# Two-block transformer kernel: the first block's output product of four tiles split into a pass over five row tiles and a pass over three

**Profiler page.** How to read it: one execution, slowest core, us unless ns; L and a number is a source line. 1 busy time by engine, 2 the same in 40 slices (tenths; PEclk the granted TensorE clock), 3 DMA queues, 4 the chain that set the end, 5 groups by cost and what they waited for, 6 DMA issues and landing times.

```text
span 2769.2 us, 36817 instructions
## 1 busy us (share of the span) xinstructions
PE 2666.7 (96%) x14748; PEld 2135.3 (77%) x14748; DVE 1855.3 (67%) x3088; ACT 1153.6 (42%) x1900; POOL 696.7 (25%) x514
## 2 busy tenths in 40 slices
PE   6999999999999998999999999999999999999997
PEld 5877677888878776787887888776787788777776
DVE  7789668876677775877467868745546548644544
ACT  3243644333242454443224464344434564444432
POOL 0000046998800003365550031000100122000100
PEclk9999999999999998999999999999999999999999
DMA  8443033554432112344442534231223322222322
GB/s 275 123 145 105 30 122 130 168 182 159 153 113 69 60 60 71 121 152 140 149 131 88 179 105 151 84 96 32 91 64 108 96 65 83 88 81 68 94 66 77
DMA packets 281115, 302.58 MB, mean 109 GB/s; under 512 B 9969, under 2 KB 263025, under 8 KB 280945
## 3 DMA queue, kind: packets, MB, share of 16 engines
q1 hardware_dynamic: 267568, 250.21, 29.0%
q0 software_dynamic: 13088, 49.55, 5.4%
q10 hardware_dynamic: 288, 0.47, 0.1%
HBM read 289.97 MB, written 2.10 MB: 105 GB/s over the span
## 4 chain that ended last, share of the span: by engine, by line
PE 85%; DVE 9%; ACT 4%; issue 1%; DMA 1%; SPq 0%; DVEq 0%; ACTq 0%
PE ps L573 82%; PE ps L786 2%; DVE wl L1420 1%; DVE hl L1426 1%; DVE adaacc L1426 1%; DMA raw<-in_w_in 1%; DVE ca L1426 1%; ACT wh L944 1%; DVE recat L1725 0%; ACT hh L944 0%; ACT recat L944 0%; DVE rawt L1426 0%; ACT att_p L944 0%; DVE uv L1426 0%; DMA stage<-in_w_ada 0%
## 5 line engine op out<-in xcount | busy, mean ns | idle before, releaser
L573 PE MATMUL ps<-hh,wh 128*128 128x512 f32 x2208 | 887.4, 402 | 18.8 <-DVE wl L1420 10.7
L573 PE MATMUL ps<-hh,wl 128*128 128x512 f32 x2208 | 864.0, 391 | 0.0
L573 PE MATMUL ps<-hl,wh 128*128 128x512 f32 x2208 | 862.9, 391 | 0.0
L1420 DVE TENSOR_TENSOR wl<-raw,wh 128x2048 fp32r<-128x2048 f32 (+3 forms) x234 | 478.1, 2052 | 143.6 <-ACT wh L944 143.3
L573 PEld LDWEIGHTS ps<-hh,wh 128*128 128x128 f32 x2208 | 414.7, 188 | 133.6 <-issue 40.0
L573 PEld LDWEIGHTS ps<-hh,wl 128*128 128x128 f32 x2208 | 414.9, 188 | 91.2
L573 PEld LDWEIGHTS ps<-hl,wh 128*128 128x128 f32 x2208 | 415.6, 188 | 79.6
L944 ACT ACTIVATE wh<-raw 128x2048 fp32r<-128x2048 f32 (+3 forms) x234 | 370.1, 1592 | 223.4 <-PE ps L573 196.2
L573 PE MATMUL ps<-fh,wh 128*128 128x512 f32 x432 | 172.1, 398 | 2.5 <-DVE wl L1420 2.5
L573 PE MATMUL ps<-fh,wl 128*128 128x512 f32 x432 | 169.0, 391 | 0.0
L573 PE MATMUL ps<-fl,wh 128*128 128x512 f32 x432 | 168.9, 391 | 0.0
(11 more groups left out here) (304 smaller groups left out, 4199.3 us busy)
## 6 DMA issues: line engine op xcount, KB each, us to landing
raw<-in_w_in SPq DMA_DIRECT2D x75, 1024.0 KB, 5.3
raw<-in_w_up SPq DMA_DIRECT2D x46, 1024.0 KB, 5.1
strewn<-in_w_ada POOLq DMA_DIRECT2D x80, 512.0 KB, 4.1
raw<-in_w_ada SPq DMA_DIRECT2D x24, 1024.0 KB, 5.3
raw<-in_w_in SPq DMA_DIRECT2D x44, 512.0 KB, 5.1
raw<-in_w_out SPq DMA_DIRECT2D x16, 1024.0 KB, 5.1
raw<-in_w_down SPq DMA_DIRECT2D x16, 1024.0 KB, 5.2
stage<-in_w_ada SPq DMA_DIRECT2D x8, 1024.0 KB, 11.7
```

What stands on the lines that cost most here:

```text
L573: return e.matmul(o, a, b, start=start, stop=stop, skip_group_check=True)
L1420: return e.tensor_tensor(o, a, b, op)
```

**Timings so far.**

| what | value |
|---|---|
| median of 3 runs | 2777.92 us |
| all runs | 2777.92, 4207.18, 2770.64 us |
| span of the profiled execution | 2769.2 us |
| mean granted TensorE clock in it | 0.981 |
| PE busy | 2666.7 us (96%) |
| VectorE busy | 1855.3 us (67%) |
| ScalarE busy | 1153.6 us (42%) |
| PE's share of the chain that ended last | 85% |
| all matmuls hh x wh of 512 columns | 2208, mean 402 ns |

**Computes.**

```python
def _token_mixers(h, w_in, conv_w, conv_b, ln_w, ln_b, lb_fwd, lb_bwd, rec_norm_w, w_out):
    proj = h @ w_in.astype(h.dtype)
    ...
    a = jax.nn.silu(_layernorm(a, ln_w, ln_b))            # 256 features: row tiles 0, 1
    ...
    att = _mixture_of_dilated_attention(...)              # 384 features: row tiles 2, 3, 4
    ...
    rec = (o_r * jax.nn.silu(g_rec.astype(f32)))          # 384 features: row tiles 5, 6, 7
    mixed = jnp.concatenate([a, att, rec], axis=-1)
    return mixed @ w_out.astype(h.dtype)

def first_block(x, c, w_ada, ...):
    for l in range(DEPTH):
        h = _rmsnorm(x, norm1_w[l]) * (1.0 + sc1) + sh1
        x = x + g1 * _token_mixers(h, w_in[l], ...)
        h = _rmsnorm(x, norm2_w[l]) * (1.0 + sc2) + sh2
        x = x + g2 * _conv_ffn(h, w_up[l], conv_f_w[l], w_down[l])
    return _rmsnorm(x, final_norm_w)
```

**Patch.** The first block's output product of output tiles 0 to 3 is done in two passes, in both layers. The first pass (`outa`) sums row tiles 5, 2, 0, 1 and 6, is put among the mains of `weave` behind the last projection, may start when these five row tiles are ready, and is added to x by VectorE. The second pass (`outb`) sums row tiles 3, 7 and 4 after `weave`, and is added to x by a second instruction per tile. The row tiles become five side lists and one list each for the others, in place of one list in a fixed order. The weights of the four tiles come as three chunks in place of two: 5 rows x 256 columns twice, and 3 rows x 512 columns. Tiles 4 to 7 are done as before.

```diff
+    "outa": (("DVE", 0.75, True),),
...
+OUT_ROWS = ((5, 2), (0, 1), (6,))
+OUT_REST = (3, 7, 4)
+OUT_AHEAD = 4
...
+    def out_ahead(l, o, j, part):
+        tag = ("o1", l)
+        b = begun(("outa", l, o), part[0])
+        for kk in OUT_ROWS[part[0]]:
+            x, at_ = (0, kk) if kk < 3 else (1, kk - 5)
+            m = out_row(j, tag, b, x, at_, kk, 128 * (o % 2), kk == OUT_ROWS[0][0], kk == OUT_ROWS[-1][-1])
+        if part[0] + 1 == part[1]:
+            m.then_inc(*up("pe_tile", ("main", ("outa", l, o)), ("w_used", j), ("h_used", tag)))
+
+    def out_rest(l, os, j):
+        tag = ("o1", l)
+        banks_ = [take("main", (tag, o)) for o in os]
+        for kk in OUT_REST:
+            x, at_ = (1, 0) if kk == 7 else (0, kk - 3)
+            for b, o in zip(banks_, os):
+                m = out_row(j, tag, b, x, at_, kk, 128 * o, kk == OUT_REST[0], kk == OUT_REST[-1])
...
+    def out_ahead(l, o, j):
+        if o == 0:
+            mods(1, l, 2)
+        add_to_x(("outa", l, o), ("outa", l), o, M.mod1, 48 * l + 16)
+
+    def out_rest(l, os, j):
+        for o in os:
+            go.wait_ge(*at("x", ("outa", l), o))
+            add_to_x((("o1", l), o), ("m2", l), o, M.mod1, 48 * l + 16)
...
-    rows = [(("row", ("o1", l), k), [after, ("g", l, 2)]) for k, after in
-            ((5, ("g", l, 0)), (2, ("s3", "1", l, 0, 3)), (6, ("g", l, 1)), (3, ("s3", "1", l, 1, 3)), (0, ("ln4", l)),
-             (1, ("ln4", l)), (4, ("s3", "1", l, 2, 3)), (7, ("rn", l, 2)))]
-    o.weave(mains, rec, scores, att, conv, rows, done=done, behind=BEHIND if l else 0.0)
+    rows = [[(("row", ("o1", l), k), [after, ("g", l, 2)])] for k, after in
+            ((5, ("g", l, 0)), (2, ("s3", "1", l, 0, 3)), (0, ("ln4", l)), (1, ("ln4", l)), (6, ("g", l, 1)),
+             (3, ("s3", "1", l, 1, 3)), (7, ("rn", l, 2)), (4, ("s3", "1", l, 2, 3)))]
+    needs = [("row", ("o1", l), k) for ks in OUT_ROWS for k in ks]
+    for x in range(OUT_AHEAD):
+        mains.append((([("outa", l, x)], len(OUT_ROWS), None if x % 2 else ("outa", l, x // 2), needs))
+    o.weave(mains, rec, scores, att, conv, *rows, done=done, behind=BEHIND if l else 0.0)
     order_out(o, 1, l)
...
-        for c in range(4):
+        for c in range(2):
+            add(("outa", l, c), (T["w_out"], l, 0, 3, 256 * c, 256), (T["w_out"], l, 5, 2, 256 * c, 256))
+        add(("outb", l), (T["w_out"], l, 3, 2, 0, 512), (T["w_out"], l, 7, 1, 0, 512))
+        for c in range(2, 4):
             add(("out", 1, l, c), (T["w_out"], l, 0, KD, 256 * c, 256))
```

More of the change, by code:

```diff
@@ L318, in side_banks @@
     return 1 if unit[0] in ("adasum", "s2", "s3", "ts", "c3", "ln1", "ln2") else 0
-IN_MAIN_BANK = ("z", "q", "iv", "g", "qk", "a", "cqk", "v2", "rope", "bv", "gate", "mg", "br", "iw", "bvt")
+IN_MAIN_BANK = ("outa", "z", "q", "iv", "g", "qk", "a", "cqk", "v2", "rope", "bv", "gate", "mg", "br", "iw", "bvt")
 AHEAD = 0.0
@@ L807, in out, with out_row @@
         features(j, tag, *[((tag, o), 0, 128 * (o % 2), 128) for o in os])
+    def out_row(j, tag, b, x, at_, kk, c0, start, stop):
+        go.wait_ge(*at("hl", tag, kk))
+        go.wait_ge(*at("wl", j))
+        return thrice(b[:, :], chunk(j, x), at_, c0, 128, M.hh[:, kk, :], M.hl[:, kk, :], start, stop)
+    def out_ahead(l, o, j, part):
[13 more added lines that the diff above has]
+                m = out_row(j, tag, b, x, at_, kk, 128 * o, kk == OUT_REST[0], kk == OUT_REST[-1])
+                if kk == OUT_REST[-1]:
+                    m.then_inc(*up("pe_tile", ("main", (tag, o)), ("w_used", j), ("h_used", tag)))
     def up_gate(l, ch, j):
@@ L921, in tensor_program @@
     tiles = {"z": z, "q": q, "iv": iv, "g": g, "qk": qk, "a": a, "cqk": cqk, "v2": v2, "rope": rope, "bv": bv, "gate": gate,
-             "mg": merge_gate, "br": branch}
-    parts = {"early": early, "adasum": adasum, "adaq": ada_quick, "adaqp": ada_quick, "sq": square, "sqf": first_square, "rd": rec_diagonal, "rl": rec_level, "ro": rec_out, "rn": rec_norm,
+             "mg": merge_gate, "br": branch, "outa": out_ahead}
+    parts = {"outb": out_rest, "early": early, "adasum": adasum, "adaq": ada_quick, "adaqp": ada_quick, "sq": square, "sqf": first_square, "rd": rec_diagonal, "rl": rec_level, "ro": rec_out, "rn": rec_norm,
              "ln1": ln_mean, "ln2": ln_var, "s1": scores, "s2": turn_scores, "s3": values, "out": out, "ug": up_gate,
@@ L1929, in top_rounds @@
             ts(sc, sc, -2e38, -8 * BIG, ALU.is_gt, ALU.mult).then_inc(*up("dve_index", ("sel", l, i)))
-    parts = {"start": start, "loaded": loaded, "split": split, "ada0": ada_first, "adaq": ada_quick, "adaqm": ada_quick, "ada": ada, "adasum": adasum, "sq": square, "sqf": first_square,
+    parts = {"outa": out_ahead, "outb": out_rest, "start": start, "loaded": loaded, "split": split, "ada0": ada_first, "adaq": ada_quick, "adaqm": ada_quick, "ada": ada, "adasum": adasum, "sq": square, "sqf": first_square,
              "es": early_scale, "er": early_row, "ed": early_mend, "mod": modulate, "row": row, "q": q, "g": g, "a": a, "cv": conv, "ln1": ln_mean, "ln3": ln_scale, "ln4": ln_out,
@@ L2240, in order_block1 @@
     conv += [((kind, l), None) for kind in ("ln1", "ln2", "ln3", "ln4")]
-    rows = [(("row", ("o1", l), k), [after, ("g", l, 2)]) for k, after in
-            ((5, ("g", l, 0)), (2, ("s3", "1", l, 0, 3)), (6, ("g", l, 1)), (3, ("s3", "1", l, 1, 3)), (0, ("ln4", l)),
-             (1, ("ln4", l)), (4, ("s3", "1", l, 2, 3)), (7, ("rn", l, 2)))]
-    o.weave(mains, rec, scores, att, conv, rows, done=done, behind=BEHIND if l else 0.0)
+    rows = [[(("row", ("o1", l), k), [after, ("g", l, 2)])] for k, after in
[3 more added lines that the diff above has]
+    for x in range(OUT_AHEAD):
+        mains.append(([("outa", l, x)], len(OUT_ROWS), None if x % 2 else ("outa", l, x // 2), needs))
+    o.weave(mains, rec, scores, att, conv, *rows, done=done, behind=BEHIND if l else 0.0)
     order_out(o, 1, l)
@@ L2276, in order_out @@
     for c in range(4):
-        j = o.use(("out", which, l, c))
+        rest = which == 1 and 2 * c < OUT_AHEAD
+        if c == 0 or not rest:
+            j = o.use(("outb", l) if rest else ("out", which, l, c))
         for os in [(0, 1)] if c == 0 else [(2 * c,), (2 * c + 1,)]:
-            o.put("out", which, l, tag, os, j)
+            if rest:
+                o.put("outb", l, os, j)
+            else:
+                o.put("out", which, l, tag, os, j)
             while n < os[-1] and not (more and n == KD - 2):
```

**Estimate beforehand.** It took a chain of short steps, not TensorE's throughput, to bound the kernel where the change acts. 13 - 7 + 2 = 8 us a layer, 16 us in two, from about 2774 us gave 2758 us, between 2743 and 2773.

**After the run.** About level: a run takes 0.42% more time than it did.

The changed kernel takes 2784.32 us (median of 4 runs, 2783.14 to 2786.68) against 2775.31 us. One of the four runs of the kernel before took 4207.18 us and is left out of the ratio; the median of its other three is 2772.70 us. The ratio is 1.0042, with a 95% interval of 1.0028 to 1.0057, so the changed kernel is slower by 0.4%, about 12 us. The profiled execution took 2786.68 us, its span is 2784.9 us (2769.2 us before).

The account below looks back on a forecast made before the run.

Parts of the forecast that it names:

- what the hoisted pass costs the side steps: End of the first block's mixers: about 4 us a layer for in-order groups, about 2 us for splits and additions, 2 us back.
- half a group of six matmuls: The chain passes PE some six times after the five rows are ready, waiting half a group each time: about 4 us.
- 2 us for splits and additions: Two weight splits and four more additions to x among the chain's ScalarE and VectorE steps: about 2 us on the path.
- a better clock: A fuller PE at the end of the mixers should keep the clock up: some 2 us can come back.
- a window in the second half with 37 matmuls in 10 us: End of the first block's mixers: only 37 matmuls fit, clock 0.85, where 45 run in the output product.
- The output product's 13.2 us: 60 matmuls leave the full output product in each layer: 13.2 us a layer at 45 to 46 in 10 us.
- A wait of 1 us for the last row: The second pass waits for row 4 with only two rows to work on rather than four: about 1 us.
- The price of two passes: Splits and additions on the chain's path, about 2 us, and the second pass's wait for row 4, about 1 us.
- The adverse case: In-order groups and buffer-waiting splits delay every chain pass by 1.3 us and 5 us more; tail over 13 us longer: about 2784 us.
- the bound on the gain from the move: Taking the matmuls out of both layers' output products saves 26 us in all, so at most 1%.
- The verdict within 2%: Whole kernel: chance 0.97 of a time within 2%, 0.01 of faster by over 2%, 0.02 of slower by over 2%.

**Why the prediction was wrong.**

- **The direction.** A gain of 8 us a layer was forecast, 16 us in all, and a time of 2758 us. The kernel became 12 us slower (ratio 1.0042, 1.0028 to 1.0057). The main cause is the place of the hoisted first pass: it stands among the last steps of the recurrence, where PE had next to no room. With the same passes, splits and additions, but with the first pass allowed only behind the recurrence's last product, the kernel took 2772.48 us beside 2773.11 us of the kernel before (ratio 0.9999, 0.9985 to 1.0014). That takes away the loss, and does not bring the forecast gain; what else was mis-sized is told below.
- **The step that failed: what the hoisted pass costs the side steps.** The forecast added 4 us a layer for side steps that find half a group of six matmuls ahead of them, and 2 us for splits and additions, and took off 2 us for a better clock: side steps longer by 4 us in all. Counted from level 4 of the third head pair's recurrence, which goes through levels of short matmuls, to the output product, they became longer by 17.0 and 12.5 us. This stretch of 40 us has two halves. In the first, up to the recurrence's last product, PE waited for 0.23, 1.30 and 1.47 us in 20 us (first layer); in the second for 3.00, 0.90, 0.78 and 0.78 us. The mean granted clock was 0.83 in both. The forecast took the whole as one with room, from a window in the second half with 37 matmuls in 10 us; its window in the first half, with 94 small ones and PE busy for 8.52 of 10 us, said otherwise. The scheduler puts a main (a group of large matmuls) whenever its estimates show no side step due, so the sixty matmuls were used up in the first half: it grew from 20.2 to 35.0 us and from 25.1 to 36.2 us, and the second half got none of them.
- **How the side steps were held up.** In the first layer the first tile was laid down whole, 15 matmuls, ahead of the recurrence's level 5, and before its rows existed. The timelines show it, start us, us, line, what; first of the kernel before, from level 4 to level 6:

```profile
317.36 2.00 PE L573 MATMUL ps<-recq,reck 64*128 64x64 f32 x32
...
320.80 2.00 PE L573 MATMUL ps<-recq,reck 64*128 64x64 f32 x32
...
325.13 2.43 PE L573 MATMUL ps<-recq,reck 64*128 64x64 f32 x32 [1.30 <-DVE reck L1420]
```

  and of the kernel after, PE first and then VectorE:

```profile
318.23 2.00 PE L579 MATMUL ps<-recq,reck 64*128 64x64 f32 x32
323.60 0.47 PE L579 MATMUL ps<-hh,wh 128*128 128x512 f32 x1 [3.36 <-issue]
...
329.66 2.00 PE L579 MATMUL ps<-recq,reck 64*128 64x64 f32 x32
```

```profile
320.89 0.68 DVE L1450 TENSOR_TENSOR reck<-reck,rectot 128x512 f32<-128x512 f32 x1
...
322.82 0.68 DVE L1450 TENSOR_TENSOR hl<-recg,hh 128x512 fp32r<-128x512 f32 x1
```

  Level 5 reads the reck that VectorE finished at 321.57 us, but PE stood at the first tile's first matmul, for which VectorE made the low part of row 5 only at 322.82 to 323.50 us. Seven of the 15 matmuls then ran at half clock (0.63 us in place of 0.39 us each), and level 5 came 11.4 us behind level 4 in place of 3.4 us. In the second layer the wait was 4.55 us, 12 matmuls stood ahead, and level 5 came 11.9 us behind level 4.
- **Wait and matmuls are two causes that cover one another.** With four of the five row tiles left out of the first pass, but the waits for all five rows kept, the first half still took 32.7 and 30.8 us: the wait grew to 5.81 us in the first layer, and level 5 ran at half clock behind it. With the pass two levels further on, the wait was gone and the first half still took 32.5 and 34.7 us, since the matmuls' own time stood among the recurrence's steps (ratio 1.0032, 1.0018 to 1.0045). Of the places tried among the side steps, only the one behind the recurrence's last product takes away both: there sixty matmuls, 13.6 us, made the second half 5.8 and 6.0 us longer. PE's idle time in it fell from 5.5 to 0.3 us, and the clock was 1.00 where it had been 0.83.
- **The output product's 13.2 us.** The count was right, but only 7.3 and 8.1 us came off. A wait of 1 us for the last row was allowed for; what limited it was VectorE, which was busy for 37 of 44 us and let PE wait 3.75 and 3.77 us for the sum of squares that the feed-forward's norm needs, in the first and the second layer. The line of the first:

```profile
414.53 3.78 PE L579 MATMUL ps<-nrm,cst 128*128 128x512 f32 x4 [3.75 <-DVE nrm L1450]
```

  VectorE's instruction for the low part of x took 0.74 to 3.00 us, median 1.72 us, while GpSimd worked (first layer). With GpSimd's sums cut to a sixteenth in these stretches the median was 0.75 us, and the output product took 38.0 us, 13.6 us less than before. The same cut in the kernel before changed nothing (ratio 1.0001, 51.6 us as without it). The forecast did not look at what VectorE would be once PE was shorter, though in the kernel before it was busy for 36.89 of 51.60 us there, and the same instruction already took up to 2.67 us, median 1.50 us. The Trainium skill, page "SBUF — State Buffer", section "Who interferes with whom", says that a VectorE instruction with two SBUF inputs contends with a GpSimd instruction that reads SBUF, and that one with at most one SBUF input, outside the 2-port perf modes, does not. The trace agrees: the addition to x, with one input in PSUM, stayed at 0.74 us beside the same GpSimd work.

  With the cut the two output products were 11.8 us shorter than in the changed kernel, but the time fell by only about 6 us (ratio 1.0019, 1.0008 to 1.0030). Part of that is a wait in the first layer's feed-forward, some 30 us behind the output product. The changed kernel does not have it, and the kernel before has it:

```profile
441.55 0.47 PE L573 MATMUL ps<-hh,wh 128*128 128x512 f32 x1 [3.17 <-DVE wl L1420]
```

  With the cut it was back, at 3.17 us. So in the first layer the changed kernel got about 3 us back behind its output product; why that wait goes there is not shown.
- **The price of two passes.** 3 us a layer were allowed for splits, additions and the last row. With both passes behind the side steps, and nothing hoisted, the kernel took 2782.21 us beside 2773.11 us (ratio 1.0036, 1.0022 to 1.0050): about 5 us a layer. About 2 us a layer of it lie in the output product (53.2 and 53.8 us against 51.6 us). Against these two passes the forecast made the hoisting worth 22 us, 13.2 - 4 + 2 us a layer. In the place of the change it was worth nothing that the intervals can tell (1.0042 against 1.0036), and behind the recurrence's last product about 10 us.
- **The adverse case, right by luck in its figure.** It said that groups of matmuls and splits waiting for a weight buffer would make the side steps longer by more than 13 us a layer, and gave 2784 us, the time that was measured. But 13 us only cancel the 13.2 us of the output product, and with the other 3 us a layer the forecast's own terms give about 2780 us. It named the right stretch, and the growth of 17.0 and 12.5 us is near its 13 us. The way was another: one long wait for rows and the matmuls' own time, not 1.3 us at every pass. ScalarE did wait 4.96 us for PE before it split the second pass's weights (first layer), but PE's own waits in this half were only the 3.36 us for the rows and 1.40 us ahead of the recurrence's last product.
- **Right:** the bound on the gain from the move, 1% of the time. The verdict within 2% held too, but that bound limits a gain and nothing in it limited the loss. A fuller stretch did have the higher clock: with the late place the second half had 1.00 where it had been 0.83. In the changed kernel the filled first half had 0.95 and 0.91, after 0.83 and 0.66, while the second half fell from 0.83 to 0.69 and 0.76, and the output product from 1.00 to 0.89 and 0.92.
- **Open:** the stretches of the profiles do not sum to the timed differences exactly. With the late place they are 4 us shorter in all than before, and the time is the same; with both passes behind, they hold 6 of 10 us. Outside them the profiles differ by as much: the time ahead of the first layer's level 4 is 317.2 to 325.0 us in the eight profiles. Whether the variants cause any of this was not settled.

**What to carry to other kernels.**

Before work is hoisted into a chain of short steps, list the idle times of the engine piece by piece, and place the work where these lie: an average over the whole stretch hides that its first half is full. Where an engine's instructions run in the order in which they are laid down, as PE's did here, a hoisted group must not stand ahead of a step that is ready before the group's own inputs are. And when one engine's stretch is shortened, look at the next one's busy time there, with the durations that it has beside its neighbours, not those that it has alone.

**What the runs showed of the hardware that was not expected.**

VectorE's instruction with two inputs in SBUF, 128 x 512, took up to 3.00 us (median 1.72 us) beside GpSimd's sums and a median of 0.75 us where they were cut, while the one with an input in PSUM took 0.74 us in both. These lines are of the output product, first of the kernel after and then with GpSimd's sums cut:

```profile
388.98 2.99 DVE L1456 SCALAR_TENSOR_TENSOR fl<-xT,acoef,fh 128x512 fp32r<-128x512 f32 x1
391.90 0.74 DVE L1456 SCALAR_TENSOR_TENSOR xT<-ps,mod,xT 128x512 f32<-128x512 f32 x1
```

```profile
394.00 0.74 DVE L1456 SCALAR_TENSOR_TENSOR fl<-xT,acoef,fh 128x512 fp32r<-128x512 f32 x1
```
